# Later experts' weights asked for in three gathers of 32 KB rows per unit in place of six of 16 KB

## The chip, the cores and the metric

The kernel runs as one program on the 8 cores of one Trainium2 chip, one sequence of the batch per core. The metric is the device time of the slowest core, in microseconds (us); lower is better.

## The reference, cut to what matters

One decoder block over a sequence of 2048 tokens of width 2048: a token mixer (two head groups, one input and one output projection), then a mixture of 32 SwiGLU experts of which each token takes two, then a final norm. All parameters are float32 in the chip's memory. What the change touches is the expert stage alone:

```
def expert_block(args):
    xblk, e = args                      # 128 tokens that chose expert e
    gu = xblk @ w_gate_up[e]            # 2048 -> 1024
    g, u = jnp.split(gu, 2, axis=-1)
    return (jax.nn.silu(g) * u) @ w_down[e]   # 512 -> 2048
```

## The kernel before, in words

The first stage (some 1120 us) computes the mixer and the routing, the last one (from some 2530 us) adds the experts' results and applies the final norm. Between them stands the expert stage, a loop over NU = 66 **units**. A unit is up to 128 tokens of one expert. Units 0 to 5 belong to experts 0 to 2, whose weights are loaded ahead of the loop by plain transfers. Units 6 to 65 (NDU = 60) belong to the 29 later experts; which expert a unit has is known only on the chip, so `dve_units` (L809) writes for each unit the row numbers of its expert's weights into `widx`, and GpSimd (POOL) fetches the rows by gathers. The units stand in the order of the experts, and each expert gets two units at least (`start`). Where a unit has the same expert as the unit before it, its row numbers are set out of range, so its gathers move no weights. I call a unit **fresh** if its gathers move weights and **repeated** if they don't: 29 are fresh and 31 repeated on every core, and for most of the stage they alternate.

A unit's weights are six **pieces** of 128 partitions x 4096 bf16 (1 MB each; 2 MB in the float32 source, 16 KB a row): pieces 0 to 3 are gate and up, 4 and 5 down. Piece i lands in `kept[0][i]`; pieces 2h and 2h+1 lie side by side there. From the landing place VectorE (DVE) copies each piece (`dve_copy`, L1168, recorded as L1171) to its home, a ring of two units (`home_of`, L1056). The copy is made for repeated units too. TensorE (PE) reads the home.

The order of work, written out by hand:

- POOL (`pool_moe`, L1099), in loop r: gathers of pieces 0, 1 of unit r+1; the scatter of unit r-2's results; the gather of the token list of unit r+9; the gather of the tokens of unit r+5; pieces 4, 5 of unit r; pieces 2, 3 of unit r+1. The gather of piece i waits until the copy of piece i of the unit before is done (`copied[i]`). POOL works in order.
- DVE (`dve_moe`, L1191), in loop r: copies of pieces 2, 3 of unit r; the product `av` of unit r (after gate-up and SiLU); the first quarter of unit r-1's result; copies of 0, 1 of unit r+1; the other three quarters; copies of 4, 5 of unit r. A copy waits for its own gather (`w_in_place[i]`) and for its home to be free.
- PE (`pe_moe`, L1266), in loop r: gate-up of unit r (32 matmuls, eight for each piece, piece i after its copy), transposes of unit r+1's tokens, down of unit r-1, transposes of `av`.

All the gathers share one queue on the core's 16 DMA engines and are served in order.

Of the kernel before, what the change touches and what calls it, by code (L numbers as in the profile page):

```python
# [7 lines left out]
BF16 = mybir.dt.bfloat16  # L8
# [10 lines left out]
NE = NG * EPG  # L19
# [10 lines left out]
NDU = NE - NSE + (2 * S - (NE - NSE)) // UT  # L30
NU = NSU + NDU
NPC = 6
PIECE = KD * 256
NHG = 5
NY = 4
# [77 lines left out]
def build():  # L113
# [27 lines left out]
    rec_d = din("rec", [128, NT * 2 * 4], I32)  # L141
    unit_d = din("unit", [128, NDU])
    start_d = din("start", [128, NE])
    wrow_d = din("wrow", [128, NPC])
    more_d = din("more", [128, NE])
    pid_d = din("pid", [128, 1])
    out_d = nc.dram_tensor("out", [S, D], F32, kind="ExternalOutput").ap()
# [8 lines left out]
    with es:  # L156
# [27 lines left out]
        recs = keep("recs", [128, NT, 2, 4], I32)  # L184
        place = keep("place", [128, NT, 2], I32)
        rowidx = keep("rowidx", [128, NDU], I32)
        widx = keep("widx", [128, NDU, NPC], I32)
        ssum = keep("ssum", [128, 3, NT])
        rstd = keep("rstd", [128, 3, NT])
        identf = keep("identf", [128, 128])  # L190
# [4 lines left out]
        basec = keep("basec", [128, NE])  # L195
        unit = keep("unit_t", [128, NDU])
        start = keep("start_t", [128, NE])
        wrow = keep("wrow_t", [128, NPC])
        pid = keep("pid_t", [128, 1])
        gainp = keep("gainp", [128, H])  # L200
        cw = keep("cw", [128, 3, BWC])
# [39 lines left out]
            sem(n) for n in ("logit_done", "logit_read", "g_shift", "g_exp", "e_diff", "e_exp"))  # L241
        chosen, rank_done, place_ready, scattered = sem("chosen"), sem("rank_done"), sem("place_ready"), sem("scattered")
        kept_g, kept_d = [sem(f"kept_g{e}") for e in range(NSE)], [sem(f"kept_d{e}") for e in range(NSE)]
        w_in_place, copied = [sem(f"w_in_place{j}") for j in range(NPC)], [sem(f"copied{j}") for j in range(NPC)]
        units_ready, gate2_in, hg_clear, tk_clear, tk_first = (sem(n) for n in ("units_ready", "gate2_in", "hg_clear", "tk_clear", "tk_first"))
        tk_full, hg_full = [sem(f"tk_full{j}") for j in range(8)], [sem(f"hg_full{j}") for j in range(NHG)]
        htr_done, hgT_done, gu_done, at_done, aT_done = (sem(n) for n in ("htr_done", "hgT_done", "gu_done", "at_done", "aT_done"))
# [561 lines left out]
        def dve_units():  # L809
# [3 lines left out]
            begun = spare[:, 0:NDU * NE].rearrange("p (u e) -> p u e", e=NE)  # L813
            ended = spare[:, NDU * NE:2 * NDU * NE].rearrange("p (u e) -> p u e", e=NE)
            per_u = extra[:, 0:7 * (NDU + 1)].rearrange("p (i u) -> p i u", u=NDU + 1)
            widf = spare[:, 0:NPC * NDU].rearrange("p (u c) -> p u c", c=NPC)
            rowf = spare[:, 384:384 + NDU]
            mi = extra[:, 448:448 + NE].bitcast(I32)
            mu, first, end, upto = (extra[:, 480 + 32 * j:480 + 32 * j + NE] for j in range(4))
# [44 lines left out]
            step(dve.tensor_scalar(out=rowf, in0=base[:, 1:], scalar1=pid[:, 0:1], scalar2=None, op0=ALU.add))  # L864
            step(dve.tensor_copy(out=rowidx[:], in_=rowf))
            step(dve.tensor_tensor(out=far[:, 1:], in0=cur[:, 1:], in1=cur[:, :NDU], op=ALU.is_equal))
            for c0, c1, n in ((0, 4, 4), (4, 6, 2)):
                step(dve.tensor_scalar(out=base[:, 1:], in0=cur[:, 1:], scalar1=float(128 * n), scalar2=None, op0=ALU.mult))
                step(dve.scalar_tensor_tensor(out=base[:, 1:], in0=far[:, 1:], scalar=FAR, in1=base[:, 1:], op0=ALU.mult, op1=ALU.add))
                step(dve.tensor_tensor(out=widf[:, :, c0:c1], in0=base[:, 1:].unsqueeze(2).to_broadcast([128, NDU, n]),  # L870
                                       in1=wrow[:, c0:c1].unsqueeze(1).to_broadcast([128, NDU, n]), op=ALU.add))
# [169 lines left out]
        with contextlib.ExitStack():  # L1041
# [10 lines left out]
            ysb = [at(f"ysb{j}", [128, D], BF16, AT_H1 + 53248 + 4096 * j) for j in range(NY - 1)] + [last_y]  # L1052
            tkf = tk[:].rearrange("p n f -> p (n f)").bitcast(F32).rearrange("p (n f) -> p n f", f=4)
            psA = ps[2][:].bitcast(BF16)

            def home_of(u, i):  # L1056

# [17 lines left out]
                                        in_offset=bass.IndirectOffsetOnAxis(ap=tk[:, u, 0:1], axis=0),  # L1075
                                        bounds_check=in_tokens, oob_is_err=False).then_inc(hg_full[u % NHG], 16)

            def pool_weights(u, i):
                rows = wgu_d.rearrange("e p c n -> (e p c) n") if i < 4 else wdn_d.rearrange("e p c n -> (e p c) n")
                if u > NSU:  # L1080
                    pool.wait_ge(copied[i], u - NSU)
                elif i < 4:
                    pool.wait_ge(gu_done, 2)
                else:
                    pool.wait_ge(dn_done, 8)
                pool.indirect_dma_start(out=kept[0][i][:, :], out_offset=None, in_=rows,  # L1086
                                        in_offset=bass.IndirectOffsetOnAxis(ap=widx[:, u - NSU, i:i + 1], axis=0),
                                        bounds_check=in_gate_up if i < 4 else in_down, oob_is_err=False).then_inc(w_in_place[i], 16)

            def pool_out(u):  # L1090
                pool.wait_ge(y_done, 4 * (u + 1))
# [2 lines left out]
                                        bounds_check=in_pairs, oob_is_err=False).then_inc(y_out[u % NY], 16)  # L1094

            in_list, in_tokens, in_pairs, in_gate_up, in_down = (
                pool.to_reg(n - 1) for n in (NE * S, S, 2 * S, NE * 128 * 4, NE * 128 * 2))

            def pool_moe():  # L1099
                pool.wait_ge(hg_clear, NHG + 1)  # L1100
                for u in range(NHG):
                    pool_tokens(u)
                for e, i in ((1, 4), (1, 5), (2, 0), (2, 1), (2, 2), (2, 3)):
                    pool_kept(e, i)
                pool.wait_ge(units_ready, 1)
                for u in range(NSU, NSU + 3):
                    pool_table(u)
                for i in (4, 5):
                    pool_kept(2, i)
                for r in range(NU):  # L1110
                    if NSU <= r + 1 < NU:
                        for i in (0, 1):
                            pool_weights(r + 1, i)
                    if r >= 2:
                        pool_out(r - 2)
                    if NSU <= r + 9 < NU:
                        pool_table(r + 9)
                    if r + NHG < NU:
                        pool_tokens(r + NHG)
                    if r >= NSU:  # L1120
                        for i in (4, 5):
                            pool_weights(r, i)
                    if NSU <= r + 1 < NU:
                        for i in (2, 3):
                            pool_weights(r + 1, i)
                for u in (NU - 2, NU - 1):
                    pool_out(u)
                for j in range(NY):
                    pool.wait_ge(y_out[j], 16 * len(range(j, NU, NY)))
# [36 lines left out]
                        act.activation(out=aT[:].rearrange("p k t -> p (k t)"), in_=psA[:, :KE * 128], func=AF.Copy).then_inc(aT_done, 1)  # L1166

            def dve_copy(u, i):  # L1168
                dve.wait_ge(w_in_place[i], 16 * (u - NSU + 1))
                ring_free(dve, u, i)  # L1170
                dve.tensor_copy(out=home_of(u, i)[:], in_=kept[0][i][:]).then_inc(copied[i], 1)  # L1171

            def dve_clear():
                dve.memset(tk[:], NONE).then_inc(tk_clear, 1)
# [207 lines left out]
def host_shared(w_ada, b_ada, norm1_g, w_in, w_out, gmlp_w_s, gmlp_b_s, gmlp_v_gain, conv_w, conv_b, norm2_g,  # L1382
                w_router_group, b_router_group, w_router_expert, b_router_expert, w_gate_up, w_down, w_ada_final,
                b_ada_final, norm_f_g, **_):
    def f(a):
        return np.ascontiguousarray(a, dtype=np.float32)
    p = np.arange(128)[:, None]
    order = (1, 0, 2, 3, 4, 5)
    vecs = [w_ada[0][:, i * D:(i + 1) * D] for i in order] + [w_ada_final[:, i * D:(i + 1) * D] for i in range(2)]
    biases = [b_ada[0][i * D:(i + 1) * D] for i in order] + [b_ada_final[i * D:(i + 1) * D] for i in range(2)]  # L1390
    tok = np.arange(NT)[None, :] * 128 + p
    return {
        "w_ada": f(np.stack(vecs).reshape(8, NAP, 2, 128, D).transpose(0, 1, 3, 2, 4)),
        "b_ada": _rows(np.stack(biases)), "gain": _rows(np.stack([norm1_g[0], norm2_g[0], norm_f_g])),
        "w_v": _tile_w(w_in[0][:, AW:2 * AW], 512), "w_u": _tile_w(w_in[0][:, :AW], 512),
        "w_c": f(w_in[0][:, 2 * AW:].reshape(KD, 128, 3, BWC, 128)[:, :, [1, 2, 0]].transpose(3, 1, 0, 2, 4).reshape(BWC, 128, KD, 384)),
        "w_out": _tile_w(w_out[0], 512),
        "wsT": f(gmlp_w_s[0].transpose(2, 0, 1).reshape(128, -1)),
        "b_s": f(gmlp_b_s[0].reshape(-1)), "v_gain_pk": f(gmlp_v_gain[0].T),
        "conv_w_pk": f(conv_w[0].reshape(3, BWC, 128).transpose(2, 0, 1).reshape(128, -1)),  # L1400
        "conv_b_pk": f(conv_b[0].reshape(BWC, 128).T),
        "wr": f(np.concatenate([w_router_group[0], w_router_expert[0]], axis=1)),
        "rb": f(np.concatenate([b_router_group[0], b_router_expert[0]])),
        "w_gate_up": f(w_gate_up[0].reshape(NE, KD, 128, 2 * DE).transpose(0, 2, 1, 3).reshape(NE, 128, 4, PIECE)),
        "w_down": f(w_down[0].reshape(NE, KE, 128, D).transpose(0, 2, 1, 3).reshape(NE, 128, 2, PIECE)),
        "ident": np.eye(128, dtype=np.float32),
        "triu": np.triu(np.ones((128, 128), np.float32), 1),
        "triu0": np.triu(np.ones((128, 128), np.float32), 0),
        "ecst": np.tile((np.arange(NE) * S).astype(np.float32)[None, :], (128, 1)),
        "rec": np.ascontiguousarray(np.stack([np.stack([tok, 2 * tok + kk, 0 * tok, 0 * tok], axis=-1) for kk in range(2)], axis=2  # L1410
                                             ).reshape(128, -1).astype(np.int32)),
        "unit": np.tile(np.arange(NDU).astype(np.float32)[None, :], (128, 1)),
        "start": np.tile((2 * np.maximum(np.arange(NE) - NSE, 0)).astype(np.float32)[None, :], (128, 1)),
        "wrow": np.concatenate([4 * p + np.arange(4)[None, :], 2 * p + np.arange(2)[None, :]], axis=1).astype(np.float32),
        "more": np.tile(np.where(np.arange(NE) < NSE, 2.0, 0.0).astype(np.float32)[None, :], (128, 1)),
        "pid": p.astype(np.float32),
    }
# [22 lines left out]
```

## Time and profile before

| | us |
|---|---|
| median of 3 runs | 2774.81 (2771.38 to 2780.78) |
| the profiled execution | 2760.67 |
| its span, core 5, the slowest | 2758.8 |
| spans of the other cores | 2702.9 to 2753.1 |
| PE busy / DVE busy / POOL busy on core 5 | 1874.7 / 1291.6 / 767.4 |
| software DMA queue (q0), share of 16 engines over the span | 70.8% |

The page gives the span in 40 slices of 69 us; the expert stage is slices 17 to 36, and in slices 21 to 35 the 16 DMA engines are busy nine tenths or more, the PE six or seven tenths. In the rows further down, a row of the stretches view has: the stretch (us from the span's start), its length, then for PE, PE's weight loads, DVE, ACT and POOL the busy time and the number of instructions, then the TensorE clock that was granted (1.00 is 2.4 GHz), the busy share of the 16 DMA engines, and GB/s. A row of the view in order of time has start, length, engine, line, operation, output<-input, count, and in brackets the engine's idle time before it and what ended it. A row of the DMA view has, per queue: packets, MB as written, and the time of these packets as a share of 16 engines over the stretch (rounding lets it pass 100%).

### The profile page before, as it was taken

How to read it: one execution, taken by the hardware profiler on the slowest of the kernel's cores; microseconds unless marked ns; L12 is line 12 of the kernel's file. 1: busy time of each engine (PE TensorE's matmuls, PEld its weight loads, DVE VectorE, ACT ScalarE, POOL GpSimd, SP SyncE). 2: the span in 40 equal slices, each digit the busy share in tenths (PEclk: the TensorE clock that was granted, in tenths of full speed). 3: DMA queues.
4: the chain of work that ended last, by engine and by line, in shares of the span. 5: the costliest groups of instructions: out<-in, count | busy, mean ns of one | idle time of the engine just before them, and what ended most of it. 6: DMA issues, size and time to landing. Idle time of an engine off the chain costs nothing.

```text
span 2758.8 us, 27887 instructions; the slowest of 8 cores (2702.9 to 2758.8 us)
## 1 busy us (share of the span) xinstructions
PE 1874.7 (68%) x9672; PEld 844.1 (31%) x9672; DVE 1291.6 (47%) x1742; ACT 436.8 (16%) x568; POOL 767.4 (28%) x705
## 2 busy tenths in 40 slices
PE   0247999999999995196676666753766666775321
PEld 0113444444444443043233332321333322332000
DVE  0135544333337876424454554532544544554556
ACT  1124111000002222021111111100111111111111
POOL 1000000000000111335555555532555555442000
PEclk9668999999999997598788898776888878887655
DMA  9895676887795776699999877999999999972664
GB/s 184 178 209 127 123 129 124 149 140 130 132 178 176 166 183 167 109 160 168 174 167 183 149 159 146 179 184 175 160 173 183 171 179 187 166 157 98 260 240 167
DMA packets 117190, 454.39 MB, mean 165 GB/s; under 512 B 51880, under 2 KB 54312, under 8 KB 70336
## 3 DMA queue, kind: packets, MB, share of 16 engines
q0 software_dynamic: 92560, 348.68, 70.8%
q1 hardware_dynamic: 24496, 103.94, 11.2%
q8 instruction: 82, 1.34, 0.2%
q14 instruction: 52, 0.43, 0.0%
HBM read 1098.49 MB, written 77.71 MB: 426 GB/s over the span
## 4 chain that ended last, share of the span: by engine, by line
DMA 43%; PE 31%; DVE 13%; issue 6%; POOL 4%; SPq 2%; ACT 1%; POOLq 1%; another core or an unknown queue 0%; DVEq 0%; ACTq 0%
DMA w<-w_gate_up,widx 29%; PE ps L921 23%; DVE w L1171 5%; PE ps L1241 3%; DMA wa<-w_ada 3%; DMA out<-ft 2%; POOL w L1086 2%; DMA xb<-x 2%; DMA w<-w_down,widx 2%; PE ps L1263 2%; DMA x_scr<-xb 1%; DVE ft L1348 1%; DVE ft L1350 1%; DMA rbb<-rb 1%; PE ps L881 1%
## 5 line engine op out<-in xcount | busy, mean ns | idle before, releaser
L1241 PE MATMUL ps<-w,hgT 128*128 128x512 bf16 x2112 | 618.9, 455 | 415.2 <-DVE w L1171 412.0
L1171 DVE COPY w<-w 128x4096 bf16<-128x4096 bf16 x360 | 430.5, 1227 | 319.6 <-DMA w<-w_gate_up,widx 255.5
L1241 PEld LDWEIGHTS ps<-w,hgT 128*128 128x128 bf16 x2112 | 225.3, 111 | 770.1 <-issue 625.9
L1086 POOL DMA_INDIRECT w<-w_gate_up,widx x240 | 261.2, 1088 | 516.1 <-DVE w L1171 454.6
L921 PE MATMUL ps<-h,wc 128*128 128x512 bf16 x1536 | 336.5, 379 | 0.0
L1263 PE MATMUL ps<-w,aT 128*128 128x512 bf16 x1056 | 245.6, 384 | 19.7 <-DVE ysb L1188 16.6
L921 PE MATMUL ps<-wo,yT 128*128 128x512 bf16 x1024 | 229.1, 383 | 1.2 <-DVE yT L678 1.2
L1188 DVE SCALAR_TENSOR_TENSOR ysb<-ps,tk,gate 128x512 bf16<-128x512 f32 x264 | 186.2, 744 | 65.7 <-PE ps L1263 58.3
L921 PEld LDWEIGHTS ps<-h,wc 128*128 128x128 bf16 x1536 | 147.9, 98 | 186.3 <-issue 11.9
L1200 DVE TENSOR_TENSOR av<-sg,ps 128x512 bf16<-128x512 f32 x66 | 45.4, 687 | 340.5 <-ACT sg L1159 336.4
L403 POOL DMA_DIRECT2D wa<-w_ada x64 | 35.5, 556 | 569.7 <-PE ps L881 569.7
L1159 ACT ACTIVATE sg<-ps 128x512 f32<-128x512 f32 x66 | 39.5, 598 | 970.9 <-PE ps L1241 939.8
L1086 POOL DMA_INDIRECT w<-w_down,widx x120 | 147.2, 1226 | 54.0 <-issue 30.8
L1361 PE MATMUL ps<-yy,identb 128*128 128x512 bf16 x128 | 55.6, 610 | 153.9 <-DVE ft L1334 124.3
L1149 ACT ACTIVATE hgT<-psT 128x1024 bf16<-128x1024 bf16 x132 | 130.1, 1023 | 84.3 <-PE psT L1228 64.7
L1263 PEld LDWEIGHTS ps<-w,aT 128*128 128x128 bf16 x1056 | 101.3, 99 | 135.5 <-issue 32.7
L921 PE MATMUL ps<-wv,h 128*128 128x512 bf16 x512 | 125.3, 406 | 24.5 <-DVE h L571 24.5
L921 PEld LDWEIGHTS ps<-wo,yT 128*128 128x128 bf16 x1024 | 99.4, 99 | 118.2 <-issue 6.2
L1228 PE MATMUL psT<-identb,hgr 128*128 128x128 bf16 x1056 | 82.8, 241 | 56.9 <-DMA hgr<-h_scr,tk 56.9
L1092 POOL DMA_INDIRECT y_scr<-ysb,tk x66 | 99.4, 1506 | 68.8 <-issue 39.5
L881 PE MATMUL ps<-wa,cb 128*32 128x512 bf16 x512 | 45.4, 436 | 104.8 <-DMA wa<-w_ada 104.8
L921 PE MATMUL ps<-h,wv 128*128 128x512 bf16 x512 | 115.5, 379 | 0.0
(174 smaller groups left out, 1528.1 us busy)
## 6 DMA issues: line engine op xcount, KB each, us to landing
wa<-w_ada POOLq DMA_DIRECT2D x64, 1024.0 KB, 10.6
xb<-x SPq DMA_DIRECT2D x16, 1024.0 KB, 12.6
x_scr<-xb SPq DMA_DIRECT2D x16, 1024.0 KB, 9.7
yy<-y_scr SPq DMA_DIRECT2D x16, 1024.0 KB, 7.3
x1t<-x_scr SPq DMA_DIRECT2D x16, 1024.0 KB, 5.3
out<-ft POOLq DMA_DIRECT2D x16, 1024.0 KB, 4.4
wc<-w_c POOLq DMA_DIRECT2D x8, 1536.0 KB, 12.9
w<-w_gate_up POOLq DMA_DIRECT2D x12, 1024.0 KB, 25.3
```

The costliest lines, as they stand in the source:

```text
L881: m = pe.matmul(ps[5][32 * g:32 * g + 32, :], lhsT=cb[:, 2 * (n % NAP) + kk, :], rhs=wa[slot][:, kk, g * 512:(g + 1) * 512], start=(n % NA ...
L921: m = pe.matmul(b[:], lhsT=lhsT, rhs=rhs, start=(k == 0), stop=(k == len(pairs) - 1))
L1086: pool.indirect_dma_start(out=kept[0][i][:, :], out_offset=None, in_=rows, in_offset=bass.IndirectOffsetOnAxis(ap=widx[:, u - NSU, i:i + 1 ...
L1092: pool.indirect_dma_start(out=y_d, out_offset=bass.IndirectOffsetOnAxis(ap=tk[:, u, 1:2], axis=0), in_=ysb[u % NY][:, :], in_offset=None, ...
L1149: act.activation(out=hgT[u % 2][:, 8 * hf:8 * hf + 8, :], in_=psT[:, hf * HALF:(hf + 1) * HALF].rearrange("p (k t) -> p k t", t=128), func ...
L1171: dve.tensor_copy(out=home_of(u, i)[:], in_=kept[0][i][:]).then_inc(copied[i], 1)
L1188: dve.scalar_tensor_tensor(out=ysb[u % NY][:, cs], in0=ps[3 + d % 3][:], scalar=tkf[:, u, 2:3], in1=gate2[:, cs], op0=ALU.mult, op1=ALU.mu ...
L1200: dve.tensor_tensor(out=av[:], in0=sg[:], in1=ps[1][:], op=ALU.mult).then_inc(act_done, 1)
L1228: m = pe.transpose(out=psT[:, k * 128:(k + 1) * 128], in_=hg[u % NHG][:, k * 128:(k + 1) * 128], identity=identb[:])
L1241: m = pe.matmul(ps[half][:], lhsT=hgT[u % 2][:, 4 * i + k, :], rhs=w[:, k, half * DE:(half + 1) * DE], start=(i == 0 and k == 0), stop=(i ...
L1263: m = pe.matmul(ps[3 + d % 3][:], lhsT=aT[:, k, :], rhs=w[k // 2][:, k % 2, og * 512:(og + 1) * 512], start=(k == 0), stop=(k == KE - 1))
L1361: m = pe.matmul(ps[n % 6][:], lhsT=identb[:], rhs=yy[j][:, k, o * 512:(o + 1) * 512], start=(k == 0), stop=(k == 1))
```

## The change

The six pieces of a later unit are asked for in three gathers of pairs: pieces 0 and 1, pieces 2 and 3, pieces 4 and 5. A row is then 32 KB of source and 16 KB of destination. The gather of a pair waits for the copies of both of its pieces, and the copies of both wait for the pair's one semaphore. Landing places, homes, the copies themselves and the order of work on each engine stay; `widx` shrinks from six to three columns.

```diff
+NLD = 3
@@
-        w_in_place, copied = [sem(f"w_in_place{j}") for j in range(NPC)], [sem(f"copied{j}") for j in range(NPC)]
+        w_in_place, copied = [sem(f"w_in_place{j}") for j in range(NLD)], [sem(f"copied{j}") for j in range(NPC)]
@@
-            for c0, c1, n in ((0, 4, 4), (4, 6, 2)):
+            for c0, c1, n in ((0, 2, 2), (2, 3, 1)):
@@
+            land = [at(f"land{h}", [128, 2 * PIECE], BF16, AT_Y + 16384 * h) for h in range(NLD)]
@@
-            def pool_weights(u, i):
-                rows = wgu_d.rearrange("e p c n -> (e p c) n") if i < 4 else wdn_d.rearrange("e p c n -> (e p c) n")
+            def pool_weights(u, h):
+
+                rows = wgu_d.rearrange("e p (h c) n -> (e p h) (c n)", c=2) if h < 2 else wdn_d.rearrange("e p c n -> (e p) (c n)")
                 if u > NSU:
-                    pool.wait_ge(copied[i], u - NSU)
-                elif i < 4:
+                    for i in (2 * h, 2 * h + 1):
+                        pool.wait_ge(copied[i], u - NSU)
+                elif h < 2:
                     pool.wait_ge(gu_done, 2)
                 else:
                     pool.wait_ge(dn_done, 8)
-                pool.indirect_dma_start(out=kept[0][i][:, :], out_offset=None, in_=rows,
-                                        in_offset=bass.IndirectOffsetOnAxis(ap=widx[:, u - NSU, i:i + 1], axis=0),
-                                        bounds_check=in_gate_up if i < 4 else in_down, oob_is_err=False).then_inc(w_in_place[i], 16)
+                pool.indirect_dma_start(out=land[h][:, :], out_offset=None, in_=rows,
+                                        in_offset=bass.IndirectOffsetOnAxis(ap=widx[:, u - NSU, h:h + 1], axis=0),
+                                        bounds_check=in_gate_up if h < 2 else in_down, oob_is_err=False).then_inc(w_in_place[h], 16)
@@
                     if NSU <= r + 1 < NU:
-                        for i in (0, 1):
-                            pool_weights(r + 1, i)
+                        pool_weights(r + 1, 0)
...
                     if r >= NSU:
-                        for i in (4, 5):
-                            pool_weights(r, i)
+                        pool_weights(r, 2)
                     if NSU <= r + 1 < NU:
-                        for i in (2, 3):
-                            pool_weights(r + 1, i)
+                        pool_weights(r + 1, 1)
@@
             def dve_copy(u, i):
-                dve.wait_ge(w_in_place[i], 16 * (u - NSU + 1))
+                dve.wait_ge(w_in_place[i // 2], 16 * (u - NSU + 1))
                 ring_free(dve, u, i)
-                dve.tensor_copy(out=home_of(u, i)[:], in_=kept[0][i][:]).then_inc(copied[i], 1)
+                dve.tensor_copy(out=home_of(u, i)[:], in_=land[i // 2][:, i % 2 * PIECE:(i % 2 + 1) * PIECE]).then_inc(copied[i], 1)
```

## Rows read from the trace of the kernel before

**Rows 1.** Spans of the cores and their mean granted clock, the two slowest.

```profile
core 5: 2758.8 us, clock 0.841
core 6: 2753.1 us, clock 0.841
```

**Rows 2.** DMA view of core 5, stretch 1150 to 2470, the expert stage.

```profile
DMA packets 71334, 225.11 MB, mean 171 GB/s; under 512 B 39874, under 2 KB 39874, under 8 KB 47973
...
q0 software_dynamic: 71269, 224.27, 95.3%
```

**Rows 3.** Stretches of core 5: two near-idle ones and an alternating one.

```profile
1520.00:1536.00 16.00, 13.93 (x68) 6.32 (x68) 9.91 (x12) 3.03 (x4) 9.21 (x8) 0.81 0.22 47
1678.00:1696.00 18.00, 13.16 (x68) 6.17 (x68) 10.18 (x11) 3.03 (x4) 10.53 (x10) 0.91 0.22 42
2250.00:2274.00 24.00, 15.86 (x68) 7.09 (x68) 11.20 (x12) 3.13 (x4) 10.02 (x10) 0.71 1.00 178
```

**Rows 4.** Groups of instructions, stretch 1230 to 2470: the copies.

```profile
L1171 DVE COPY w<-w 128x4096 bf16<-128x4096 bf16 x342 | 409.6, 1227 | 319.6 <-DMA w<-w_gate_up,widx 255.5 <-DMA w<-w_down,widx 61.5 <-issue 2.1
```

**Rows 5.** DVE in order of time, 2256 to 2276 (units 52 and 53).

```profile
2256.95 1.23 DVE L1171 COPY w<-w 128x4096 bf16<-128x4096 bf16 x1 [5.19 <-DMA w<-w_gate_up,widx]
2262.82 0.69 DVE L1200 TENSOR_TENSOR av<-sg,ps 128x512 bf16<-128x512 f32 x1 [4.64 <-ACT sg L1159]
...
2265.13 2.35 DVE L1171 COPY w<-w 128x4096 bf16<-128x4096 bf16 x2
...
2269.37 1.25 DVE L1171 COPY w<-w 128x4096 bf16<-128x4096 bf16 x1
2272.11 3.50 DVE L1171 COPY w<-w 128x4096 bf16<-128x4096 bf16 x3 [1.48 <-DMA w<-w_down,widx]
```

**Rows 6.** POOL in order of time: a gather of piece 0; one of 4; one of 0.

```profile
1692.65 1.24 POOL L1086 DMA_INDIRECT w<-w_gate_up,widx  x1 [4.93 <-DVE w L1171]
...
2250.38 1.50 POOL L1086 DMA_INDIRECT w<-w_down,widx  x1 [0.27 <-issue]
...
2267.10 1.24 POOL L1086 DMA_INDIRECT w<-w_gate_up,widx  x1 [7.17 <-DVE w L1171]
```

**Rows 7.** PE in order of time: gate-up matmuls after a wait for copies.

```profile
1682.84 5.30 PE L1241 MATMUL ps<-w,hgT 128*128 128x512 bf16 x16 [5.09 <-DVE w L1171]
...
2258.33 3.57 PE L1241 MATMUL ps<-w,hgT 128*128 128x512 bf16 x8 [2.85 <-DVE w L1171]
...
2274.62 6.40 PE L1241 MATMUL ps<-w,hgT 128*128 128x512 bf16 x16 [4.00 <-DVE w L1171]
```

**Rows 8.** Stretches of core 5 right after the gather at 1692.65.

```profile
1692.70:1695.20 2.50, 2.50 (x14) 1.14 (x12) 2.50 (x5) 0.60 (x1) 2.18 (x2) 1.00 0.00 0
1695.20:1696.20 1.00, 0.97 (x5) 0.24 (x3) 1.00 (x2) 0.00 (x0) 0.41 (x1) 1.00 0.84 123
```

**Rows 9.** First and last of 22 places fresh, repeated, fresh: gather of piece 0.

```profile
1259.86 1.24 POOL L1086 DMA_INDIRECT w<-w_gate_up,widx  x1 [6.45 <-DVE w L1171]
...
2431.81 1.24 POOL L1086 DMA_INDIRECT w<-w_gate_up,widx  x1 [6.39 <-DVE w L1171]
```

**Rows 10.** The same two places: copies that follow the landing of piece 5.

```profile
1263.89 2.54 DVE L1171 COPY w<-w 128x4096 bf16<-128x4096 bf16 x2 [0.51 <-DMA w<-w_down,widx]
...
2434.08 4.66 DVE L1171 COPY w<-w 128x4096 bf16<-128x4096 bf16 x4
```

**Rows 11.** DMA view: 768 to 814 (wo, 32 KB rows), 1768 to 1778 (pieces), 1687 to 1692 (small).

```profile
q0 software_dynamic: 509, 7.55, 98.8%
...
q0 software_dynamic: 221, 1.68, 102.0%
...
q0 software_dynamic: 286, 0.00, 2.5%
```

**Rows 12.** DMA view of core 4: 1682 to 1694 (core 5 near idle), 1700 to 1712.

```profile
DMA packets 896, 2.54 MB, mean 212 GB/s; under 512 B 532, under 2 KB 532, under 8 KB 640
...
DMA packets 557, 1.95 MB, mean 163 GB/s; under 512 B 320, under 2 KB 320, under 8 KB 320
```

More of the change, by code:

```diff
@@ L143, in build @@
     start_d = din("start", [128, NE])
-    wrow_d = din("wrow", [128, NPC])
+    wrow_d = din("wrow", [128, NLD])
     more_d = din("more", [128, NE])
@@ L186, in build @@
         rowidx = keep("rowidx", [128, NDU], I32)
-        widx = keep("widx", [128, NDU, NPC], I32)
+        widx = keep("widx", [128, NDU, NLD], I32)
         ssum = keep("ssum", [128, 3, NT])
@@ L197, in build @@
         start = keep("start_t", [128, NE])
-        wrow = keep("wrow_t", [128, NPC])
+        wrow = keep("wrow_t", [128, NLD])
         pid = keep("pid_t", [128, 1])
@@ L815, in dve_units @@
             per_u = extra[:, 0:7 * (NDU + 1)].rearrange("p (i u) -> p i u", u=NDU + 1)
-            widf = spare[:, 0:NPC * NDU].rearrange("p (u c) -> p u c", c=NPC)
+            widf = spare[:, 0:NLD * NDU].rearrange("p (u c) -> p u c", c=NLD)
             rowf = spare[:, 384:384 + NDU]
@@ L1096, in build @@
             in_list, in_tokens, in_pairs, in_gate_up, in_down = (
-                pool.to_reg(n - 1) for n in (NE * S, S, 2 * S, NE * 128 * 4, NE * 128 * 2))
+                pool.to_reg(n - 1) for n in (NE * S, S, 2 * S, NE * 128 * 2, NE * 128))
             def pool_moe():
@@ L1413, in host_shared @@
         "start": np.tile((2 * np.maximum(np.arange(NE) - NSE, 0)).astype(np.float32)[None, :], (128, 1)),
-        "wrow": np.concatenate([4 * p + np.arange(4)[None, :], 2 * p + np.arange(2)[None, :]], axis=1).astype(np.float32),
+        "wrow": np.concatenate([2 * p + np.arange(2)[None, :], p], axis=1).astype(np.float32),
         "more": np.tile(np.where(np.arange(NE) < NSE, 2.0, 0.0).astype(np.float32)[None, :], (128, 1)),
```

## The prediction

> **What bounds the kernel now.** I looked first at the cores: core 5 ends last, core 6 is 5.7 us behind it [rows 1], so the sum is made for core 5. Then at the DMA view of the expert stage: over 1320 us the software queue alone takes 95.3% of the time of 16 engines [rows 2]. The stretches say the same of a single piece of the stage: at 2250 to 2274 the DMA share is 1.00 while PE works 15.9 of 24 us and DVE 11.2 [rows 3]. So in the expert stage the 16 DMA engines are the bound, and every other engine waits for them. What is left beside that bound are holes, where the queue runs dry: 1520 to 1536 and 1678 to 1696 have a DMA share of 0.22 [rows 3]. Two questions decide: does the change make the engines' work less, and does it make the holes larger.
>
> **Where the holes come from.** Only a landing place that has been copied out can be asked for again. Take fresh unit 52, repeated unit 53, fresh unit 54. Piece 3 of unit 52 lands at 2256.9; the copy, eight matmuls (3.57 us [rows 7]) and SiLU follow, `av` starts at 2262.8, the copies of pieces 0 and 1 of unit 53 at 2265.1 [rows 5], and POOL asks for piece 0 of unit 54 at 2267.1 [rows 6], 10.2 us after the landing. A gather's data starts about 2.5 us after its issue: behind the one at 1692.65 [rows 6] the engines are idle to 1695.2 and busy from there [rows 8]. So new data could flow at 2269.6. In the queue are by then only pieces 4 and 5 of unit 52, asked for at 2250.4 [rows 6], and they last until 2272.1 [rows 5]. The margin is 2.5 us. Core 5 has 22 places of this pattern. At the first, POOL asks at 1259.9 [rows 9] and piece 5 lands at 1263.9 [rows 10], margin 1.5; at the last it asks at 2431.8 [rows 9] and the copies run through from 2434.1, of which the second is piece 5, so it had landed by 2435.3 [rows 10], margin at most 1.0. Read in the same way all 22 lie between -0.5 and 4.2 us, with a median of 1.5. The chain behind piece 3 is hidden, but barely.
>
> **The change, part by part.**
>
> *Less work for POOL.* 180 gathers of 1.0 to 1.5 us [rows 6] go. Nearly all of that is idle time of POOL or lies beside a full DMA queue: the gather of piece 4 goes out 6.5 us before piece 3 lands (2250.4 against 2256.9, [rows 5, 6]). Worth 0 on the path; from above, one gather (1.3 us) at the few places where POOL is late.
>
> *Fewer small packets.* Each row out of range still makes a packet: 31 repeated units x 6 x 128 = 23808 of the 39874 small ones [rows 2]. Half of them go, 11904, and with 180 gathers fewer 180 x 16 = 2880 completions, in all 14784. 286 small packets alone took 2.5% of 16 x 5 us, 7 ns each [rows 11]. That is 14784 x 7 / 16 = **6 us less**. They could cost nothing where an engine waits for memory (0), or more if those in between cost more than those alone (10, an allowance).
>
> *Larger rows.* Are 16 KB packets cheaper a byte than 8 KB ones? The wo weights come in the new size: 98.8% of 16 x 46 us for 7.55 MB is 96.3 us of engine a MB; pieces alone: 102.0% of 16 x 10 us for 1.68 MB is 97.1 [rows 11], 0.8% more. The bounds are 0 and, as the share is rounded on so short a stretch, about 2.5%. The fresh gathers move 29 x 6 x 1.049 = 182 MB, 182 x 97.1 / 16 = 1105 us of all engines; 0.8% to 2.5% of it is 9 to 28 us. I take 1.3%, **14 us less**, and keep 0 and 28.
>
> *The Trainium skill* speaks for more (DMA: Bandwidth & Descriptors, Anatomy of one DMA): each DMA has a fixed cost of about 2.0 us beside its bytes. By that rule 87 fresh gathers fewer would be worth up to 174 us, if it were paid one after the other; the trace disagrees, since at a share of 1.00 [rows 3] no engine time is left over between gathers for it to be paid from.
>
> *Pieces come in pairs: the matmuls.* Now piece 2 is copied and multiplied while piece 3 is on its way. Afterwards both are there at once, when piece 3 lands. DVE copies piece 2 first, and PE begins as late after the landing as it does today with piece 3, but with 16 matmuls instead of 8. Eight take 3.57 us after a wait; sixteen took 5.30 and 6.40 [rows 7], the first of them at the lower clock. So `av` comes 1.7 to 2.8 us later: **+2.2**.
>
> *The pair's two copies.* POOL asked for piece 0 after one copy; it must now see two, of 1.23 us [rows 4, 5]: **+1.1** (0 where POOL is late anyway). The whole chain from piece 3 to the next data grows by 3.3 us (bounds 1.7 to 4.0).
>
> *What 3.3 us do to the margins.* Taken from each of the 22, they leave a hole of 1.6 us on the mean. The margins are read at the last engine to finish; the others run dry up to a microsecond sooner, which makes it up to 2.4. I take 1.9: 22 x 1.9 = **42 us more** (35 to 53; with a growth of 1.7 only some 16).
>
> *The long holes.* Where two repeated units stand in a row (three places, the first and the last in [rows 3]) the queue is dry already, so all of the chain counts. There piece 5's landing leads. The copy of piece 4, made today before the wait (2269.4, [rows 5]), moves behind it: +1.2. For the later `av` and results ahead of it I allow 1.0, and for the pair's second copy before the reissue 1.2. 3 x 3.4 = **10 us more** (6 to 14).
>
> *Relief from the neighbour.* While core 5 was near idle, core 4 moved 212 GB/s against 163 before [rows 12] with about the same mix. Both cores' holes grow by some 50 us; in these the other's packets run faster, on bytes of weights by about an eighth: **7 us less** (0 to 12).
>
> *Other edits.* The copies, `ring_free`, the matmuls and the token gathers stay, and `dve_units` writes half the columns outside any wait: 0. The copies of pieces 0 and 1 come up to 1.2 us later, and behind them POOL's gather of pieces 4 and 5; it has 6.5 us less 2.5 to spare, and saves a gather ahead of it: 0, if that cover is gone up to 1 us a unit. Pairs of fresh units (three, at 1790 to 1930) keep a full queue: 0.
>
> **Sum.** -6 -14 +42 +10 -7 = +25 us. The profiled execution took 2760.7 (span 2758.8), so 2786 for one like it. The median of the runs shown is 2774.8, 14 above that execution; on it I put the same 25: **2800 us**. Core 6 has nearly the same pattern and start, so it can't be passed over as the slowest: it may end last instead, at about the same time.
>
> **The rivals.**
>
> 1. *The margins hold.* If the sixteen matmuls run near the fast clock and the skew of the engines absorbs the rest, the growth is 1.7: +16 +6 -6 -14 = about 0, 2765 to 2783. For it: PE's share is low and its matmuls after short waits are fast. Against: both groups of sixteen in [rows 7] begin slow, and the new wait is longer than theirs.
>
> 2. *Larger rows pay (the other side).* Mechanism: the 16 engines are the bound, each packet has a fixed part, and halving the packets takes it off. At the upper bounds this is -28 -10 -12, against +16 to +30 of holes: -20 to -35, 2740 to 2760. A fixed cost of each gather, borne by the engines, would act the same way. It decides if a pair of 8 KB packets costs more than 2.5% above one of 16 KB, or if the holes grow by less than 1.2 us a place. For it: the share of 1.00, in which such a cost could be hidden. Against: 96.3 and 97.1 [rows 11].
>
> 3. *The pair starves the queue.* Sixteen matmuls at the lower clock throughout (2 x 3.57), POOL later behind the second copy also for pieces 4 and 5: growth of 5 us a place, 22 x 3.8 + 15 - 27 = +70, 2830 to 2860.
>
> 4. *The row is cut again.* If the 32 KB row went out as two 16 KB ones, the 14 would be lost: 2814, within my own range. wo's 7.55 MB in 509 packets speak against it: at 16 KB each 461 are data, and the rest small [rows 11].
>
> **How the numbers follow.** The forecast has 0.60 (its own range 2785 to 2822), rival 1 0.16, rival 2 0.15, rival 3 0.09. Predicted is the likeliest, 2800. Range: all of the forecast and of rival 1, and the nearer half of rival 2 and a little of 3: 2758 to 2834. About 0.3% (8.3 us) is what a measurement of this kernel can tell from no change: slower by more, 0.60 + 0.09 - 0.01 = 0.68; within, 0.16 + 0.01 = 0.17; faster 0.15.
>
> **What would show it.** The DMA share of 1150 to 2470 falls (q0's 95.3% to about 91%); issue of a repeated unit's successor comes 13 to 14 us after the landing of pieces 2 and 3 rather than 10.2; PE shows groups of sixteen of 5.3 to 6.4 us behind that landing; two copies of 1.2 us follow each landing; small packets fall by about 14800; q0's time a MB falls by 1 to 2%. I am wrong if the issue comes within 12 us of the landing (rival 1), if the time a MB falls by 4% (rival 2), or if sixteen matmuls take 7 us (rival 3).

## The result, and the profile after

The changed kernel is slower: median 2812.1 us against 2777.8, ratio 1.014 (95% interval 1.010 to 1.018). The forecast was 2800 us and +25 us; +34 were measured, with bounds of +28 and +50 by the interval, so the size lies a little above the forecast.

Cores 5 and 6 are the slowest again, as in [rows 1]:

```profile
core 5: 2807.2 us, clock 0.836
core 6: 2811.8 us, clock 0.840
```

The DMA view of core 5, stretch 1150 to 2520 (the stage is longer now), answers to [rows 2]:

```profile
DMA packets 46189, 224.93 MB, mean 164 GB/s; under 512 B 25873, under 2 KB 25873, under 8 KB 33972
...
q0 software_dynamic: 46125, 224.10, 90.2%
```

The same MB go through, but over a stretch 50 us longer, and the queue's share of it has fallen from 95.3% to 90.2%. Small packets fell by 14000 (39874 to 25873), as the count of rows out of range and completions said (14784 over the whole stage). The large packets are the 32 KB rows whole: 46189 less 33972, so 12217, are not under 8 KB, where the kernel before had 23361 (71334 less 47973). So the engines have somewhat less to do and are idle much more.

Where they are idle: stretches of core 5, one of the alternating places and two of the three long holes ([rows 3] shows the same two before).

```profile
2264.00:2270.00 6.00, 5.37 (x28) 2.38 (x26) 6.00 (x7) 0.60 (x1) 1.98 (x2) 1.00 0.39 49
1517.00:1537.00 20.00, 14.47 (x74) 6.43 (x72) 13.50 (x14) 3.03 (x4) 10.27 (x7) 0.91 0.19 40
1681.00:1704.00 23.00, 17.96 (x93) 8.16 (x91) 15.91 (x18) 3.62 (x5) 10.30 (x8) 0.93 0.19 43
```

The first row is new in kind: 6 us with a share of 0.39 between two fresh units, where the kernel before had a full queue. To size it over all places I took from the DMA packets, in steps of 0.25 us from the landing of piece 3 to 8 us after the issue for the next fresh unit, 16 less the number of busy engines. The 22 alternating places hold 0.95 us of idle engines each before and 3.63 after (20.9 and 79.9 us in all); the three long holes 46.3 and 52.4.

The chain at that place, unit 50. Pieces 2 and 3 land together. DVE in order of time:

```profile
2254.29 2.36 DVE L1172 COPY w<-land 128x4096 bf16<-128x4096 bf16 x2 [8.22 <-DMA land<-w_gate_up,widx]
2262.27 0.69 DVE L1201 TENSOR_TENSOR av<-sg,ps 128x512 bf16<-128x512 f32 x1 [5.62 <-ACT sg L1160]
2263.21 0.75 DVE L1189 SCALAR_TENSOR_TENSOR ysb<-ps,tk,gate 128x512 bf16<-128x512 f32 x1 [0.26 <-PE ps L1264]
2263.88 2.35 DVE L1172 COPY w<-land 128x4096 bf16<-128x4096 bf16 x2
```

PE in the same stretch, in order of time:

```profile
2255.66 5.68 PE L1242 MATMUL ps<-w,hgT 128*128 128x512 bf16 x16 [8.56 <-DVE w L1172]
```

And POOL, the gather of pieces 0 and 1 for the next fresh unit:

```profile
2266.99 0.99 POOL L1090 DMA_INDIRECT land<-w_gate_up,widx  x1 [8.59 <-DVE w L1172]
```

Two copies in one group behind an 8.2 us wait, then sixteen matmuls in 5.68 us where eight took 3.57 [rows 7], `av` 8.0 us after the landing where it was 5.9 [rows 5], and the issue 12.8 us after it where it was 10.2 [rows 5, 6]. Over the 22 places the issue comes 12.9 us after the landing on the mean, against 9.8 before: the chain grew by 3.1 us.

DVE's waits for the landings of weights grew with it, in the stretch 1230 to 2470 from 319.6 us of idle [rows 4] to 390.2:

```profile
L1172 DVE COPY w<-land 128x4096 bf16<-128x4096 bf16 x326 | 382.2, 1221 | 390.2 <-DMA land<-w_gate_up,widx 346.4 <-DMA land<-w_down,widx 43.8
```

### The profile page after: what moved, and what is told of

It reads as the page before. It is cut to its first block, busy times and chain, and to the rows that moved or that the text cites. A ratio compares the mean times of both kernels' runs of the same rounds, so it can differ in the third digit from the quotient of the medians.

```text
span 2811.8 us, 27704 instructions; the slowest of 8 cores (2746.5 to 2811.8 us)
## 1 busy us (share of the span) xinstructions
PE 1840.0 (65%) x9672; PEld 833.6 (30%) x9672; DVE 1286.2 (46%) x1742; ACT 432.7 (15%) x568; POOL 582.2 (21%) x525
## 4 chain that ended last, share of the span: by engine, by line
DMA 37%; PE 37%; DVE 15%; issue 5%; POOL 2%; SPq 2%; ACT 1%; POOLq 1%; DVEq 0%; another core or an unknown queue 0%; ACTq 0%
PE ps L922 24%; DMA land<-w_gate_up,widx 20%; DMA land<-w_down,widx 6%; PE ps L1242 6%; DVE w L1172 6%; PE ps L1264 3%; DMA wa<-w_ada 3%; DMA out<-ft 2%; DMA xb<-x 2%; DVE ysb L1189 1%; DVE ft L1349 1%; DVE ft L1351 1%; DMA rbb<-rb 1%; PE ps L882 1%; DVE ft L1335 1%
## 5 line engine op out<-in xcount | busy, mean ns | idle before, releaser
L1242 PE MATMUL ps<-w,hgT 128*128 128x512 bf16 x2112 | 600.2, 449 | 511.8 <-DVE w L1172 509.5
L1172 DVE COPY w<-land 128x4096 bf16<-128x4096 bf16 x360 | 421.7, 1221 | 402.9 <-DMA land<-w_gate_up,widx 350.2
L1090 POOL DMA_INDIRECT land<-w_gate_up,widx x120 | 118.6, 989 | 735.4 <-DVE w L1172 714.8
L1264 PE MATMUL ps<-w,aT 128*128 128x512 bf16 x1056 | 238.7, 379 | 3.2 <-DVE w L1172 3.2
L1096 POOL DMA_INDIRECT y_scr<-ysb,tk x66 | 155.6, 2357 | 82.5 <-DVE ysb L1189 80.3
L670 DVE TENSOR_TENSOR pre<-ps,cT 128x512 f32<-128x512 f32 x32 | 22.2, 692 | 199.3 <-PE ps L922 199.3
L1229 PE MATMUL psT<-identb,hgr 128*128 128x128 bf16 x1056 | 70.5, 220 | 58.9 <-DMA hgr<-h_scr,tk 58.9
```

Of the source, the lines that this page charges most:

```text
L1090: pool.indirect_dma_start(out=land[h][:, :], out_offset=None, in_=rows, in_offset=bass.IndirectOffsetOnAxis(ap=widx[:, u - NSU, h:h + 1], ...
L1096: pool.indirect_dma_start(out=y_d, out_offset=bass.IndirectOffsetOnAxis(ap=tk[:, u, 1:2], axis=0), in_=ysb[u % NY][:, :], in_offset=None, ...
L1172: dve.tensor_copy(out=home_of(u, i)[:], in_=land[i // 2][:, i % 2 * PIECE:(i % 2 + 1) * PIECE]).then_inc(copied[i], 1)
L1229: m = pe.transpose(out=psT[:, k * 128:(k + 1) * 128], in_=hg[u % NHG][:, k * 128:(k + 1) * 128], identity=identb[:])
L1242: m = pe.matmul(ps[half][:], lhsT=hgT[u % 2][:, 4 * i + k, :], rhs=w[:, k, half * DE:(half + 1) * DE], start=(i == 0 and k == 0), stop=(i ...
L1264: m = pe.matmul(ps[3 + d % 3][:], lhsT=aT[:, k, :], rhs=w[k // 2][:, k % 2, og * 512:(og + 1) * 512], start=(k == 0), stop=(k == KE - 1))
```

## The experiments

**Theory:** the loss is the longer chain from the landing of pieces 2 and 3 to the next issue (matmuls in one lump, then two copies before the reissue), and the larger gather by itself is a gain of some 20 us. **Rival:** the large gather itself costs, by landing late or by worse rows.

**Both waits, without the large gathers.** In the kernel before:

```diff
-                    pool.wait_ge(copied[i], u - NSU)
+                    for k in (i, i ^ 1):
+                        pool.wait_ge(copied[k], u - NSU)
@@
-                dve.wait_ge(w_in_place[i], 16 * (u - NSU + 1))
+                for k in (i, i ^ 1):
+                    dve.wait_ge(w_in_place[k], 16 * (u - NSU + 1))
```

> The kernel before with both waits of the pairs and nothing else: six gathers of 16 KB rows stay, but a copy waits for both landings of its pair and a gather waits for both copies. Theory (the waits cost, the rows and packets give back): the same longer chain as in the changed kernel (issue of the next fresh unit's piece 0 some 13.5 us after the landing of pieces 2 and 3, not 10.2) and none of the 20 us of engine time saved, so 15 to 25 us slower than the changed kernel: ratio to before 1.018 to 1.022, about 2830 us. Rival (the large gather itself costs, by later landing or worse rows, and the waits are free): as before, ratio 1.000.

Measured: ratio 1.0204 (1.0174 to 1.0235). With every gather as before, the whole loss is there and more. Its DMA view from 1230 to 2430 on core 5 shows the fallen share, and the idle of the 22 places is 3.87 us each, as in the changed kernel:

```profile
q0 software_dynamic: 62501, 195.63, 90.3%
```

The rival is out: the loss needs no large gather. The distance to the changed kernel's 1.014 is 0.6% or some 18 us, and the large gathers would be expected to give back about that. The intervals of the two ratios overlap by a hair, and one more thing tells the two kernels apart. At two of the 22 places of this run (units 40 and 50) the gather that asks for the next fresh unit took 5.46 us in place of 0.99, beside a group of copies, and these two hold 8.6 and 10.0 us of idle engines. The other twenty hold 3.4 each. In the changed kernel no gather of weights took over 1.7 us. The two places hold some 12 us more than two of the others would, so part of this run's loss may be these gathers and not the longer waits, and what the large gathers give back is less sure than the 18 us look.

```profile
2267.35 5.46 POOL L1087 DMA_INDIRECT w<-w_gate_up,widx  x1 [8.56 <-issue]
```

**Each wait by itself.** Only the second part of the diff above (copies wait for both landings):

> The kernel before, only the copies wait for both landings of the pair; each gather still waits for its own copy alone. Theory: the term of the sixteen matmuls (+2.2 us of chain a place) and copy 4 behind the landing of 5 alone: two thirds of the cost, +25 to +35 us, ratio 1.009 to 1.013. Rival (reissue is what costs, since it takes a piece out of the queue): within 5 us of before.

Measured: 1.0101 (1.0071 to 1.0130). Only the first part (gathers wait for both copies):

> The kernel before, only the gathers wait for both copies of the pair; each copy still waits for its own landing. Theory: +1.1 us of chain a place against a median margin of 1.5 us, so mostly hidden: +8 to +18 us, ratio 1.003 to 1.006. Rival (reissue is what costs): most of the loss, ratio 1.012 or more.

Measured: 1.0058 (1.0037 to 1.0079). The queue's row from 1230 to 2430 on core 5, with the landing wait alone:

```profile
q0 software_dynamic: 64612, 201.46, 93.6%
```

With the reissue wait alone:

```profile
q0 software_dynamic: 65087, 202.73, 94.4%
```

The idle of the 22 places is 2.23 us each with the first and 1.56 with the second (0.95 with neither, 3.87 with both). The two alone cost 1.0% and 0.6%, together 2.0%, more than their sum of 1.6%. A margin that hides part of each and can be used only once would do that; the intervals leave it open, and part of the 2.0% may be the two slow gathers above.

**Large gathers where they touch the chain less.** Only pieces 4 and 5 in one gather:

```diff
-            def pool_weights(u, i):
+            def pool_weights(u, h):
+                rows = wgu_d.rearrange("e p c n -> (e p c) n") if h < 4 else wdn_d.rearrange("e p c n -> (e p) (c n)")
                 if u > NSU:
-                    pool.wait_ge(copied[i], u - NSU)
+                    for i in ((h,) if h < 4 else (4, 5)):
+                        pool.wait_ge(copied[i], u - NSU)
@@
-                dve.wait_ge(w_in_place[i], 16 * (u - NSU + 1))
+                dve.wait_ge(w_in_place[min(i, 4)], 16 * (u - NSU + 1))
```

> Only pieces 4 and 5 are fetched in one gather of 32 KB rows; pieces 0 to 3 stay in four gathers of 16 KB rows. Theory: the chain behind piece 3 is as before; a third of the savings of engine time (about 7 us) against +1.2 us in the three long holes: -6 to +2 us, ratio 0.998 to 1.001. Rival (a large gather costs in itself): a third of the loss, ratio 1.004 to 1.005.

Measured: 0.9991 (0.9968 to 1.0013). Pieces 0, 1 and pieces 4, 5 in pairs, 2 and 3 alone, with four gathers a unit:

```diff
+            pieces_of = ((0, 1), (2,), (3,), (4, 5))
+            load_of = (0, 0, 1, 2, 3, 3)
@@
+                    for i in pieces_of[h]:
+                        pool.wait_ge(copied[i], u - NSU)
@@
+                dve.wait_ge(w_in_place[load_of[i]], 16 * (u - NSU + 1))
```

> Pieces 0, 1 in one gather and 4, 5 in one; pieces 2 and 3 stay in two. Theory: the sixteen matmuls leave the chain, the second copy before the reissue stays (+1.1 us a place), and two thirds of the savings of engine time come in: ratio 0.999 to 1.003. Rival (each large gather costs): two thirds of the loss, 1.009.

Measured: 1.0013 (0.9987 to 1.0040). Its queue's row of core 5 from 1230 to 2430:

```profile
q0 software_dynamic: 48194, 200.11, 94.2%
```

Two of the three pairs cost nothing on balance that can be measured. It is a balance: the pair 0, 1 does lengthen the chain (the issue comes 10.7 us after the landing, and the 22 places hold 1.2 us of idle each), and fewer packets and larger rows pay for it. The loss comes in with the third, pieces 2 and 3, whose landing starts the chain. That is read from the difference of two runs; no run merged pieces 2 and 3 alone.

**Taking the matmuls out of the chain.** DVE's copies of pieces 0 and 1 of unit r+1 move ahead of its wait for SiLU of unit r; `ring_free` holds at that point already. In the changed kernel:

```diff
+                    if NSU <= r + 1 < NU:
+                        for i in (0, 1):
+                            dve_copy(r + 1, i)
                     if r < NU:
                         dve.wait_ge(silu_done, r + 1)
...
-                    if NSU <= r + 1 < NU:
-                        for i in (0, 1):
-                            dve_copy(r + 1, i)
```

> The changed kernel (three gathers), with DVE's copies of pieces 0 and 1 of unit r+1 moved ahead of its wait for SiLU of unit r. Theory (the cost of the pairs is the chain landing of 2 and 3, matmuls, SiLU, av, copies, reissue): matmuls, SiLU and av leave that chain, the next fresh unit is asked for some 6 us after the landing instead of 13.5, the holes of the alternating places close and the long ones shrink from 15 to about 9 us, and only the savings of the pairs are left: ratio to before 0.975 to 0.982, and 15 to 20 us below the same move in the kernel with six gathers. Rival (the pairs cost by themselves, by late landing): still 1% above that kernel.

Measured: 0.9875 (0.9836 to 0.9914). The same move in the kernel before:

> The kernel before (six gathers), with the same move of the copies of pieces 0 and 1. Theory: core 5's 82 us without DMA work shrink to about 35, the DMA engines' work stays: ratio 0.981 to 0.987. Rival (av comes too late where the next unit is fresh, since DVE now waits for its landing first, and down and results of the unit before are held up): 0.995 to 1.005.

Measured: 0.9930 (0.9903 to 0.9957). The direction is the theory's: with the chain shortened, the kernel with three gathers goes from 1.4% slower than the kernel before to 1.2% faster. Most of the 1.2% is the move itself, which brings 0.7% with six gathers. Both ratios miss their stated ranges, though (0.975 to 0.982, and 0.981 to 0.987). To see why, the four kernels ran once more on one chip:

> The kernel before once more, to have its trace from the same chip as the next three. Both theories: as before, ratio 1.000. Open between them is why closing the alternating holes brought 0.7% and not the 1.3 to 1.9% that their idle time promised. Theory (memory shared with the neighbour core): the time of a MB in the weights' packets is some 1% lower here than in the two kernels with the early copies on this same chip. Rival (that chip was merely slower in the earlier run): the time of a MB is the same in all four.

> The changed kernel on the same chip as the kernel with three gathers and early copies. Theory: ratio to before 1.010 to 1.018 again; idle DMA time of core 5 about 140 us, time of a MB lower than before, since both neighbours leave each other more holes. Rival: the time of a MB is that of before.

> Three gathers and the copies of pieces 0 and 1 ahead of the wait for SiLU, a second time. Theory: ratio 0.984 to 0.991, so 2.5% below the changed kernel on one chip; time of a MB about 1% above the changed kernel's. Rival: time of a MB equal.

> Six gathers and the early copies, a second time. Theory: ratio 0.990 to 0.996, 12 to 18 us above the kernel with three gathers and early copies; time of a MB the highest of the four. Rival: time of a MB equal in all.

Measured: the changed kernel 1.0130 (1.0075 to 1.0185), with early copies 0.9920 (0.9887 to 0.9952), just outside its stated 0.984 to 0.991; six gathers with early copies 0.9934 (0.9906 to 0.9962). The queue's row of core 5 from 1230 to 2430, in the kernel before:

```profile
q0 software_dynamic: 64529, 202.61, 96.3%
```

In the changed kernel:

```profile
q0 software_dynamic: 39576, 195.73, 90.1%
```

With three gathers and early copies:

```profile
q0 software_dynamic: 42025, 207.24, 97.0%
```

With six gathers and early copies:

```profile
q0 software_dynamic: 65389, 204.91, 97.4%
```

The share times 16 x 1200 us, divided by the MB, is the engine time of a MB: 91.3, 88.4, 89.9 and 91.3 us. Three readings. First, early copies alone leave the time of a MB where it was (91.3 both), so a neighbour that is busier does not explain the missed ranges; that theory fell. What does is the share: it rose only from 96.3% to 97.4%, 13 us of 1200, because in the kernel before most alternating places were nearly full already (0.95 us of idle each) and parts of the long holes stay. Second, under early copies three gathers need 1.5% less engine time a MB than six (91.3 to 89.9), about the 20 us forecast for small packets and rows together. The earlier pair of runs, on another chip, gives the same two values, and the other cores of this one 0.7 to 1.8%. Third, in the changed kernel another 1.7% goes (89.9 to 88.4) with the same gathers and more holes, and 0.7 to 1.6% on the other cores.

This third part goes with idle time and not with the rows, as the runs of the waits show. All three have six gathers and ran on one chip; worked out in the same way from their rows above, the time of a MB is 89.4 us at a share of 94.4%, 89.2 at 93.6% and 88.6 at 90.3%. And a trace shows the neighbour of [rows 12] doing it. In the kernel before, sort core 5's 8 KB packets of 1240 to 2440 by how busy core 4's engines were at that moment: they took 658 ns on the mean where core 4's were under 30% busy, and 791 where they were over 90%. Sorted by any of the other six cores, the packets beside an idle one took 733 to 785 ns.

With three gathers and early copies (the second run) the place of unit 50 reads like this on DVE, in order of time:

```profile
2199.72 4.63 DVE L1172 COPY w<-land 128x4096 bf16<-128x4096 bf16 x4 [6.22 <-DMA land<-w_gate_up,widx]
```

And on POOL:

```profile
2205.11 0.99 POOL L1090 DMA_INDIRECT land<-w_gate_up,widx  x1 [0.64 <-issue]
```

Four copies in one group, and the issue 5.4 us after the landing instead of 12.8.

The advantage of three gathers over six under early copies was 0.55% in the first of these two runs and 0.14% in the second, where 12 to 18 us were expected and the medians differ by 1 us. Its intervals overlap both times. That it saves engine time is seen, but on the core that counts the saving stood idle. Core 6 ended last in both profiled executions (2758.1 and 2759.1 us). Its queue's row from 1230 to 2430, with three gathers and early copies:

```profile
q0 software_dynamic: 41421, 202.80, 95.1%
```

With six gathers and early copies:

```profile
q0 software_dynamic: 64785, 202.69, 96.8%
```

The same MB in the same 1200 us: the time of a MB fell from 91.7 to 90.0 us, and the share fell with it. The pair of runs before shows it on core 6 too (96.5% with six gathers, 95.2% with three). One cause in sight is that the chain is still the longer one, 5.4 us from landing to issue against 4.1 on the mean of core 6's places; that it is the whole of it was not tested.

## Why the prediction was right, and where its sizes were off

- **The bound** (16 DMA engines, holes beside them): borne out. The time came through the holes, and shortening the chain that opens them is the only edit that made the kernel measurably faster.
- **The chain, +3.3 us a place:** measured 3.1 on the mean, with the issue at 12.9 us where 13 to 14 were forecast. The matmuls' term (+2.2) shows as `av` 2.5 us later after the landing (5.6 to 8.2 on the mean of the 22), the second copy as the rest (0.6 of the 1.1 forecast). The runs with one wait alone split the loss 1.0% to 0.6%, near the two to one of the terms.
- **What the chain does to the holes, +42 us:** the mis-sized term, and the largest error of the sum. The idle of the 22 places grew by 22 x 2.68 = 59 us, 2.7 us each instead of 1.9. The chain was right, so it is the cover that was overrated: I read the margin at the last engine to finish and allowed up to a microsecond for the others. The rest stood idle sooner than that.
- **The long holes, +10 us:** 6 measured (46.3 to 52.4).
- **Small packets and rows, -20 us:** 1.5% of the engine time of a MB, so of some 1260 us of engine time 19. The terms inside are nearer to each other than forecast (6 and 14): a small packet took 10 ns on the mean of the stage and not 7, which makes 9 us, and the larger rows made the weights' packets 0.9% cheaper on the mean of the eight cores (the two runs with early copies on one chip), some 10 us. As a gain in run time it is known less well: up to 18 us between the run with both waits and the changed kernel, 1 us on the last core under early copies.
- **Relief from the neighbour, -7 us:** it exists, as packets of 658 ns beside an idle core 4 and 791 beside a busy one show, a sixth less where an eighth was taken, but its size in the run time is not settled. In the two executions of the result the queue's engine time fell from 1258 us (95.3% of 1320) to 1236 (90.2% of 1370), by 22 us for packets, rows and relief together, where the prediction had 27. On the one chip of the last four runs it fell by 3.2% a MB (91.3 to 88.4), some 40 us.
- **The sum:** the same two rows leave 62 us without the queue's work before and 134 after, 72 more where the holes were to bring 52. So between the two executions from which the terms are read the sum is -22 + 72 = +50, twice the +25 forecast, and core 5's span did grow by 48 us. That the medians differ by only 34 comes from the execution before, which lay 17 us under its median of 2777.8; the one after lay 2 above its own. The mechanism was right and the holes were sized too small, and the nearness of +34 to +25 is in part luck.
- **POOL, 0:** its busy time on core 5 fell from 767.4 to 579.8 us, and nothing came of it, as said. The kernel with two pairs of three merged has fewer gathers too and is no faster.
- **A fixed 2.0 us for each DMA** (the Trainium skill, DMA: Bandwidth & Descriptors, Anatomy of one DMA): the runs show some 20 us of engine time saved, and not the 174 that it would be if each gather paid it in turn. In a full queue it is hidden, then. A gather into an empty queue does show a delay of its own, 2.5 us from issue to data [rows 6, 8].
- The rivals: margins did not hold (issue beyond 12 us after the landing), larger rows pay only 1.5% with the small packets, sixteen matmuls took 5.7 us, not 7, and the 32 KB rows were not cut.

## What to carry to other kernels

Merging two transfers merges their waits. Before doing it, find the landing whose consumer chain ends in the next request, and compare the lump of work that is now behind it with the time for which the queue is still filled; in this kernel pairs 0-1 and 4-5 could be merged without a loss on balance, and adding pair 2-3 brought one of some 1.3%. An estimate of the cover must go by all 16 engines, not by the last one to finish. If the bound is a queue, first take compute out of the path from landing to reissue; here that was one moved block of DVE copies, worth 0.7% with six gathers. With three the kernel is 0.8 to 1.2% faster than before, the lowest medians found, but not told apart from six gathers with the same move.

## What the runs showed that I had not expected

- The queue runs dry engine by engine. With margins of 1.5 us at the last of 16 engines and a chain longer by 3.1 us, 2.7 us of all engines were lost, not 1.6.
- Engine time a MB depends on how much the core's neighbour leaves idle: 91.3 us with 96.3% of the queue's time in use, 88.4 with 90.1% and larger rows, of which the larger rows explain about half.
- POOL's scatters of results became slower in the changed kernel, 1506 ns each before and 2357 after (page rows of `y_scr`), one of them 4.62 us beside a group of copies. At this place it cost nothing: the next gather of weights behind it went out at 2276.4, and the pair asked for at 2267.0 was landing until 2283.4. In the run with both waits and six gathers the same slowness fell on gathers that the queue was waiting for, at two places, and there it cost some 5 to 7 us each.

```profile
2269.01 4.62 POOL L1096 DMA_INDIRECT y_scr<-ysb,tk  x1 [1.02 <-DVE ysb L1189]
```
